# An expert weight ring two deep by matrix, an eleventh early matrix, and reordered ends in a two-layer encoder

## The edit

- Experts 0 to 2 fill the nine slots as before. Expert 3's gate stays in `ahead`; its up matrix goes into a new slot, `wide`, which is the memory of `xn` and `hT` made one buffer, as soon as the router logits are done; its down goes where expert 0's was. Expert 4 takes the rest of expert 0's slots and expert 1's down slot. From expert 5 on, even and odd experts have one slot for each of their three matrices, so expert e takes the slots of e - 2; three ring slots are left out of the cycle until the next layer.
- The down matrix is loaded with rows (p, h, j) in place of (h, p, j): one run of 16 KB for a partition in place of two of 8 KB. To fit it, the gate and up products read columns 4m + 2(q % 2) + {0, 1} in place of a contiguous half.
- At the end of a layer x is put into the sums by TensorE before the last two experts. In the last layer the final gain is spread by TensorE, DVE multiplies by it straight from PSUM, ACT squares from PSUM by quarters, and the scaling and the stores are halved over two engines and two queues.
- At the start the second half of x goes on ACT's queue, the small loads that ACT issued move behind later w_in loads, eight warm-up products run on TensorE, and the lower bounds are computed after the first norm is applied.

```diff
-def third_of(l, g):
-
-    return 2 if g == 2 else slot_of(l, MIX_LOADS + 3 * g) // 3
+def place(l, e, k):
+
+    a = slot_of(l, MIX_LOADS) // 3
+    b = 1 - a
+    if e < DEPTH_E:
+        return 3 * (a, b, 2)[e] + k
+    if e == DEPTH_E:
+        return (AHEAD, WIDE, 3 * a + 2)[k]
+    if e == DEPTH_E + 1:
+        return (3 * a, 3 * a + 1, 3 * b + 2)[k]
+    return ((6, 7, 3 * a + 2), (3 * b, 3 * b + 1, 8))[e % 2][k]
...
-        xn = sb("xn", [P, NT, D])
-        hT = sb("hT", [P, KC, S])
+        wide = sb("wide", [P, SLOT_W])
+        xn = wide[:, 0:NT * D].rearrange("p (t d) -> p t d", t=NT)
+        hT = wide[:, NT * D:SLOT_W].rearrange("p (c s) -> p c s", c=KC)
...
-            yield 2, slot(s0 + 2).rearrange("p (h n) -> p h n", h=2), \
-                wd[l, e, :, :].rearrange("(h p j) d -> p h (j d)", h=2, p=P)
+        def expert_load(l, e, k, s):
+
+            if k < 2:
+                w = (t["w_expert_gate"], t["w_expert_up"])[k]
+                return slot3(s, KC, FE), w[l, e, :, :].rearrange("(p c) f -> p c f", c=KC)
+            return slot(s).rearrange("p (h n) -> p h n", h=2), \
+                t["w_expert_down"][l, e, :, :].rearrange("(p h j) d -> p h (j d)", h=2, p=P)
...
-            for half in range(2):
-                columns = slice(512 * half, 512 * half + 512)
-                sp.dma_start(x[:, :, columns], t["x"].rearrange("b (t p) d -> p (b t) d", p=P)[:, :, columns]).then_inc(s_x[half], 16)
+            sp.dma_start(x[:, :, 0:512], t["x"].rearrange("b (t p) d -> p (b t) d", p=P)[:, :, 0:512]).then_inc(s_x[0], 16)
...
-                def part_in(e, g, k):
-                    _, d, src = list(expert_loads(l, e, 3 * third_of(l, g)))[k]
-                    wait(sp, "down_mm" if k == 2 else "gu_mm", l, e - 2)
-                    sp.dma_start(d, src).then_inc(landed[3 * third_of(l, g) + k], 16)
-
-                def expert_in(e, g):
-                    for k, d, src in expert_loads(l, e, 3 * third_of(l, g)):
-                        wait(sp, "down_mm" if k == 2 else "gu_mm", l, e - 2)
-                        sp.dma_start(d, src).then_inc(landed[3 * third_of(l, g) + k], 16)
-
-                part_in(AHEAD_E, 0, 1)
-                _, d, src = list(expert_loads(l, AHEAD_E + 3, 3 * third_of(l, 0)))[0]
-                wait(sp, "gu_mm", l, 1)
-                sp.dma_start(d, src).then_inc(landed[3 * third_of(l, 0)], 16)
-                part_in(AHEAD_E, 0, 2)
-                for e in range(AHEAD_E + 1, AHEAD_E + 3):
-                    expert_in(e, e % 3)
-                part_in(AHEAD_E + 3, 0, 1)
-                part_in(AHEAD_E + 3, 0, 2)
-                for e in range(AHEAD_E + 4, AHEAD_E + 6):
-                    expert_in(e, e % 3)
-                with sp.Fori(2, (NE - 5) // 3) as i:
-                    for g in range(3):
-                        expert_in(i * 3 + 3 + g, g)
-
+                def part_in(e, k, s, used):
+
+                    wait(sp, used[0], l, used[1])
+                    d, src = expert_load(l, e, k, s)
+                    sp.dma_start(d, src).then_inc(landed[s], 16)
+
+                for e, k, used in ((3, 1, ("logit_mm", NT)), (4, 0, ("gu_mm", 1)), (4, 1, ("gu_mm", 1)), (3, 2, ("down_mm", 1)),
+                                   (4, 2, ("down_mm", 2)), (5, 0, ("gu_mm", 2)), (5, 1, ("gu_mm", 2)), (5, 2, ("down_mm", 3)),
+                                   (6, 0, ("gu_mm", 3)), (6, 1, ("gu_mm", 3)), (6, 2, ("down_mm", 4)),
+                                   (7, 0, ("gu_mm", 6)), (7, 1, ("gu_mm", 6)), (7, 2, ("down_mm", 6))):
+                    part_in(e, k, place(l, e, k), used)
+                if l == DEPTH - 1:
+                    wait(sp, "gu_mm", l, DEPTH_E + 1)
+                    sp.dma_start(fin_row, t["final_norm_g"].rearrange("(o n) -> o n", o=1)).then_inc(s_fin, 16)
+
+                with sp.Fori(1, (NE - 2 - LOOP_E) // 2) as i:
+                    for b in range(2):
+                        for k in range(3):
+                            part_in(i * 2 + (LOOP_E + b), k, place(l, LOOP_E + b, k),
+                                    ("down_mm" if k == 2 else "gu_mm", i * 2 + (LOOP_E + b - 1)))
...
-                for i in (0, 1, 3, 4, 2):
-                    k, d, src = parts[i]
-                    wait(sp, "down_mm" if k == 2 else "gu_mm", l, NE - 4 + i // 3)
-                    sp.dma_start(d, src).then_inc(landed[3 * third_of(l, (g0, g1)[i // 3]) + k], 16)
-                k, d, src = parts[5]
-                wait(sp, "down_mm", l, NE - 3)
-                sp.dma_start(d[:, 0:1, :], src[:, 0:1, :]).then_inc(landed[3 * third_of(l, g1) + k], 16)
+                for e, k in ((NE - 2, 0), (NE - 2, 1), (NE - 1, 0), (NE - 1, 1), (NE - 2, 2)):
+                    part_in(e, k, place(l, e, k), ("down_mm" if k == 2 else "gu_mm", e - 1))
+                wait(sp, "down_mm", l, NE - 2)
+                s = place(l, NE - 1, 2)
+                d, src = expert_load(l, NE - 1, 2, s)
+                sp.dma_start(d[:, 0:1, :], src[:, 0:1, :]).then_inc(landed[s], 16)
                 sp.dma_start(d[:, 1:2, :], src[:, 1:2, :]).then_inc(s_half, 16)
...
-            def gate_up(b, s0, at_ahead=False):
-
-                wg, wu = ahead_gate if at_ahead else slot3(s0, KC, FE), slot3(s0 + 1, KC, FE)
+            def gate_up(b, s):
+
+                wg, wu = slot3(s[0], KC, FE), slot3(s[1], KC, FE)
                 for c in range(KC):
                     for q in range(4):
                         m = pe.matmul(part(HB, b)[32 * q:32 * q + 32, :], hs[:, b, c % 2, c // 2, :],
-                                      (wg, wu)[q // 2][:, c, 256 * (q % 2):256 * (q % 2) + 256],
+                                      (wg, wu)[q // 2][:, c, :].rearrange("p (m j) -> p m j", j=4)[:, :, 2 * (q % 2):2 * (q % 2) + 2],
                                       start=(c == 0), stop=(c == KC - 1))
...
+            def x_to_sums(tt):
+
+                for q in range(4):
+                    pe.matmul(part(SUMS[q], tt), ident, x[:, tt, 256 * q:256 * q + 256], start=False, stop=True,
+                              skip_group_check=True)
...
+                for e in range(OVER_E, NE - 2):
+                    expert(l, e, e % 2, loaded(l, e), gain=e - OVER_E if l == DEPTH - 1 else None)
+                    x_to_sums(e - OVER_E)
...
+            def squares_final():
+
+                for q in range(4):
+                    wait(act, "sum_last", DEPTH - 1, q + 1)
+                    if q == 3:
+                        wait(act, "x_done", DEPTH - 1, 1)
+                    for tt in range(NT):
+                        m = square(part(SUMS[q], tt), spare[:, tt, 256 * q:256 * q + 256], ssq[:, tt, q:q + 1])
+                    inc(m, "squares")
...
+            def out_final():
+
+                wait(act, "rstd_in", DEPTH, 1)
+                for half in range(2):
+                    xs = xn[:, 0, 512 * half:512 * half + 512]
+                    inc(A(xs, xs, ACT.Copy, scale=rstd[:, 0:1]), "yn_in")
+                wait(act, "yn_in", 0, 2)
+                act.dma_start(t["out"][0, 0:P, 512:D], xn[:, 0, 512:D]).then_inc(s_out, 16)
+                wait(act, "xn_in", 0, 2)
+                act.dma_start(t["out"][0, P:2 * P, 512:D], xn[:, 1, 512:D]).then_inc(s_out, 16)
...
-                for q in range(4):
-                    wait(dve, "sum_last", l, q + 1)
-                    xs = x[:, :, 256 * q:256 * q + 256]
-                    inc(V.tensor_tensor(xs, xs, SUMS[q][:, :].rearrange("p (t n) -> p t n", t=NT), ALU.add), "x_done")
-
-            inverse_root(DEPTH, 1, 0, NT, D)
-            dve.wait_ge(s_fin, 16)
-            for tt in range(NT):
-                inc(V.scalar_tensor_tensor(out=xn[:, tt, :], in0=x[:, tt, :], scalar=rstd[:, tt:tt + 1], in1=fin_g,
-                                           op0=ALU.mult, op1=ALU.mult), "xn_in")
...
+                if l < DEPTH - 1:
+                    for q in range(4):
+                        wait(dve, "sum_last", l, q + 1)
+                        inc(V.tensor_copy(x[:, :, 256 * q:256 * q + 256], SUMS[q][:, :].rearrange("p (t n) -> p t n", t=NT)),
+                            "x_done")
+
+            wait(dve, "fin_in", 0, 2)
+            for q in (3, 0, 1, 2):
+                if q == 3:
+                    wait(dve, "sum_last", DEPTH - 1, 4)
+                else:
+                    wait(dve, "squares", DEPTH, q + 1)
+                m = V.tensor_tensor(xn[:, :, 256 * q:256 * q + 256], SUMS[q][:, :].rearrange("p (t n) -> p t n", t=NT),
+                                    fin_g[:, 256 * q:256 * q + 256].unsqueeze(1).broadcast_to([P, NT, 256]), ALU.mult)
+                if q == 3:
+                    inc(m, "x_done")
+            link(m)
+            wait(dve, "squares", DEPTH, 4)
+            inc(V.tensor_reduce(ss, ssq, AX_X, ALU.add), "mean_in")
+            wait(dve, "mean_in", DEPTH, 1)
+            link(V.tensor_scalar(rs0, ss, -0.5 / D, -0.5 * EPS, ALU.mult, ALU.add))
+            wait(dve, "root", DEPTH, 1)
```

(76 more changed lines are left out.)

180 lines of the change are left out of this document (95 added, 85 removed).

## The computation

```python
for l in range(DEPTH):
    h = _rmsnorm(x, attn_norm_g[l])
    x = x + _mixer(h, w_in[l], sink_logits[l], lower_bounds[l], hgrn_norm_g[l],
                   w_up_attn[l], w_up_hgrn[l], w_out[l])
    h = _rmsnorm(x, ffn_norm_g[l])
    y = _hier_moe(h.reshape(B * L, D), w_router_group[l], ...)
    x = x + y.reshape(B, L, D).astype(x.dtype)
return _rmsnorm(x, final_norm_g)
...
# of one expert, on the tokens routed to it
(jax.nn.silu(hb @ w_gate[e]) * (hb @ w_up[e])) @ w_down[e]
```

## Where the time went without the edit

| | us |
|---|---|
| time, median of three (lowest to highest) | 1412.63 (1411.32 to 1413.5) |
| the profiled execution, its own time | 1413.55 |
| its span in the trace | 1411.8 |
| TensorE busy / DVE busy / ACT busy | 1170.3 / 518.0 / 346.6 |
| bytes moved by DMA, mean rate | 468.71 MB, 332 GB/s |
| first product of the mixer begins, layer 0 / layer 1 | 13.04 / 711.42 |
| first two units of w_in in the chain of waits, layer 0 / layer 1 | 15.59 / 13.81 |
| first gate_up begins, layer 0 / layer 1 | 265.22 / 961.83 |
| last gate_up begins, layer 0 / layer 1 | 695.51 / 1386.25 |

### One profiled run, no edit

One profiled execution on the slowest core, in us unless ns is written; L12 is line 12 of the kernel. 1 busy time (PEld: TensorE's weight loads), 2 busy tenths in 40 slices (PEclk: granted clock), 3 DMA queues, 4 the chain that ended last, 5 costly groups with the idle time before them and its releaser, 6 DMA issues.

```text
span 1411.8 us, 26899 instructions
## 1 busy us (share of the span) xinstructions
PE 1170.3 (83%) x11345; PEld 739.1 (52%) x11345; DVE 518.0 (37%) x1185; ACT 346.6 (25%) x980; POOL 4.6 (0%) x11
## 2 busy tenths in 40 slices
PE   7999999898776777776799999998986776777765
PEld 6778886444333333333487888854433333333332
DVE  3563442554232232232345534336432232232323
ACT  2346740122111111111124467111211111111111
POOL 0000000000000000000000000000000000000000
PEclk9999999999898998989999999999999898999998
DMA  9923364699999999999994233558999999999995
GB/s 325 327 90 120 120 238 179 241 425 422 425 425 420 425 425 422 426 424 423 411 383 152 90 128 129 225 232 332 424 424 422 426 426 426 427 425 428 426 423 221
DMA packets 76853, 468.71 MB, mean 332 GB/s; under 512 B 15128, under 2 KB 19408, under 8 KB 43984
## 3 DMA queue, kind: packets, MB, share of 16 engines
q1 hardware_dynamic: 75808, 466.59, 81.2%
q0 software_dynamic: 144, 0.52, 0.1%
q10 hardware_dynamic: 800, 0.07, 0.0%
HBM read 466.12 MB, written 1.05 MB: 331 GB/s over the span
## 4 chain that ended last, share of the span: by engine, by line
PE 52%; DMA 30%; DVE 8%; issue 6%; ACT 2%; SPq 0%; DVEq 0%; ACTq 0%
DMA ring<-in_w_expert_up 22%; PE unit L557 13%; PE score L765 12%; PE unit L554 7%; DMA late<-in_w_expert_up 6%; PE turn L787 4%; DVE yaT L1721 3%; DMA late<-in_w_expert_gate 2%; PE out L708 2%; PE unit L708 2%; PE score L637 1%; PE turn L779 1%; PE score L692 1%; PE unit L680 1%; PE turn L680 1%
## 5 line engine op out<-in xcount | busy, mean ns | idle before, releaser
L765 PE MATMUL score<-ring,qT 128*32 128x256 f32 x2752 | 191.7, 433 | 94.2 <-issue 69.5
L1720 DVE TENSOR_SCALAR yaT<-yaT 64x256 f32<-64x256 f32 x64 | 18.2, 285 | 517.8 <-ACT qT L1197 517.8
L557 PE MATMUL unit<-hT,ring 128*128 128x256 f32 x896 | 199.0, 380 | 0.0
L765 PEld LDWEIGHTS score<-ring,qT 128*32 128x32 f32 x2752 | 109.0, 124 | 170.9 <-issue 112.5
L557 PEld LDWEIGHTS unit<-hT,ring 128*128 128x128 f32 x896 | 168.2, 190 | 24.8 <-issue 3.0
L765 PE MATMUL score<-late,qT 128*32 128x256 f32 x1280 | 96.8, 465 | 60.3 <-issue 42.6
L749 PE MATMUL score<-x,ft 128*32 128x256 f32 x1024 | 130.1, 636 | 5.5 <-issue 5.2
L1196 ACT ACTIVATE yaT<-score 64x256 f32<-64x256 f32 x64 | 24.1, 377 | 420.9 <-PE score L765 420.9
L1721 DVE RECIPROCAL yaT<-yaT 64x256 f32<-64x256 f32 x64 | 111.7, 1745 | 2.2
L765 PEld LDWEIGHTS score<-late,qT 128*32 128x32 f32 x1280 | 52.9, 132 | 102.6 <-issue 88.5
L787 PE MATMUL turn<-ring,ft 128*32 128x256 f32 x1408 | 86.7, 387 | 6.6 <-DMA ring<-in_w_expert_down 0.9
(11 more groups left out here) (238 smaller groups left out, 1341.3 us busy)
## 6 DMA issues: line engine op xcount, KB each, us to landing
ring<-in_w_expert_up SPq DMA_DIRECT2D x44, 2048.0 KB, 38.2
ring<-in_w_expert_gate SPq DMA_DIRECT2D x42, 2048.0 KB, 33.7
ring<-in_w_expert_down SPq DMA_DIRECT2D x42, 2048.0 KB, 37.1
late<-in_w_expert_gate SPq DMA_DIRECT2D x20, 2048.0 KB, 33.5
late<-in_w_expert_up SPq DMA_DIRECT2D x20, 2048.0 KB, 38.0
gate<-in_w_expert_down SPq DMA_DIRECT2D x20, 2048.0 KB, 36.8
ring<-in_w_in SPq DMA_DIRECT2D x19, 2048.0 KB, 19.3
ring<-in_w_out SPq DMA_DIRECT2D x4, 2048.0 KB, 8.7
```

The costliest lines, as they stand in the source:

```text
L557: m = pe.matmul(b[:, 256 * a:256 * a + 256], w[:, c, c0 + P * a:c0 + P * a + P], h[:, c, :], start=(c == 0), stop=(c == KC - 1))
L765: m = pe.matmul(part(HB, b)[32 * q:32 * q + 32, :], hs[:, b, c % 2, c // 2, :], (wg, wu)[q // 2][:, c, 256 * (q % 2):256 * (q % 2) + 256], ...
```

## Measured

The edit saved 1.4% of the run time.

The kernel after takes 1394.57 us (median of four, 1391.4 to 1395.4), the kernel before 1413.07 us beside it: a ratio of 0.9864, 95% interval 0.9843 to 0.9886. The kernels of the experiments are compared with this median of 1394.57 us, which was not measured beside them.

What follows compares the result with a forecast made beforehand. The prediction took the weight stream to bound both expert stages. Savings of 0 (layer 0), 2.4 (layer 1), 2 (tail), 1 (start) and 2 us (rate), about 7 us, gave 1405 us, range 1397 to 1413.

Steps and rivals of the forecast that it cites:

- the forecast's first: Both expert stages: the weight stream bounds them, 14.8 us an expert; only an earlier stream, bubbles and the run's two ends count.
- The eleventh place: Before each layer's first expert is done: expert 3's up matrix streams in idle DMA time, 4.9 us gained per layer.
- the bubble: Expert 4's down load waits for expert 1's down product: about 4 us lost in layer 0, 2.5 us in layer 1.
- The second bubble: Layer 0, where expert 7's gate load waits for expert 5: about 1 us more lost.
- The rate: Weight stream: down matrices in one run per partition make fewer descriptors, perhaps half a per cent, 0 to 4 us, say 2.
- The start: First two units, 15.6 us against 13.8 in layer 1: later small loads may return 1 us.
- The tail: End of the run: add moved to TensorE, squares read from PSUM, scaling split over two engines, about 2 us saved.
- The rival: First experts, both layers: gate-up products half as fast, 3.5 us longer each, ring stalls, about 1425 us; slower given 0.11.

## Looking back

### Why the forecast was right in direction and too small

**The main cause of the measured gain was not in the sum.** The forecast was 1405 us (1397 to 1413), about 7 us less than before; measured were 1394.6 us, 18.5 us less. Of these, 8.5 us come from TensorE's shorter loop over experts, which the two-deep ring made possible: it holds two experts in place of six. With nothing but a loop body of six experts put back, the time went from 1394.6 to 1403.1 us. The stage, from the end of a layer's first gate_up to the start of its last, went from 415.0 us in both layers to 420.5 and 419.7 us, and the loads of program code in it from 10 and 10 packets of 16 KB to 36 and 18 (before: 36 and 17). The step that failed is the forecast's first: that a stage ends when the weight stream does, and so only an earlier stream, its bubbles and the two ends count. It took the stream's length from the weights alone and put the loads of code at nothing, without a reason. A DMA share of 1.01 says that the engines are full; it does not say with what.

How the code costs that much is shown only in part. The table has the time from expert 8's gate_up to expert 28's, and the stops of TensorE over 0.6 us in which nothing it needed was missing, added up over the stage; each cell has layer 0, then layer 1.

| kernel | code packets | experts 8 to 28, us | stops, us |
|---|---|---|---|
| before (body of six, runs of 8 KB) | 36, 17 | 300.4, 296.6 | 15.1, 1.3 |
| after (body of two) | 10, 10 | 293.8, 293.6 | 1.4, 0 |
| after with a body of six | 36, 18 | 299.7, 295.4 | 16.8, 2.9 |
| after with no loop | 30, 30 | 298.4, 297.8 | 5.8, 1.5 |
| after with a body of four | 13, 14 | 295.1, 293.9 | 5.9, 1.9 |
| after with runs of 8 KB | 9, 9 | 295.2, 295.3 | 1.8, 0 |

The bytes of code are 1.0 us of layer 0's 5.5 us with the body of six. Two more ways were seen. The first is weights that land late: with no loop TensorE had no such stop between experts 8 and 28, and this part was still 4.7 and 4.2 us longer. In layer 0 that is three single loads that landed about 1.5 us late, each just behind a code packet and always eight packets apart, and the stream did not win the time back. With the body of six there were four, which make up its 5.9 us, and two of them had no stop near. The second way is the stops, up to 4.4 us at a time with the body of six, with the clock down to 0.50: behind one the queue had no free place and the stream fell to 317 GB/s for 3 us, and in layer 1 the only one lies in a step that was 5.1 us longer, all of that layer's 4.7 us. How the 8.5 us divide between the two ways, and why a late landing comes with every eighth packet, stays open.

That a stop is a wait for code is inferred: the profile names no one that TensorE waited for. But all 20 of them in eight traces end 1.2 to 1.9 us after a packet of code. The kernel with no loop, 1401.8 us, shows that no jump back is needed for the loss.

The 8.5 us were measured inside the new ring. The kernel before, three deep, had the same kind of stops, and took 5.2 and 1.3 us longer over experts 8 to 28 than the kernel after with its runs of 8 KB and a body of two. That is near the 5.9 and 1.8 us that the body of six cost in the new ring, so a short body would probably have been worth much the same in the old one; no run shows it.

**The eleventh place and the bubble.** The forecast was that expert 3's up matrix, loaded early, gains 4.9 us a layer, less a bubble of 5 us in layer 0 and 2.5 us in layer 1, net 0 and 2.4. Measured with the early load taken away: 2.3 us and 2.5 us in the stages (of the latter 0.9 us where the load acts), 4.1 us in the time. The mechanism was right in both layers: the queue waits for expert 1's down product and the stream falls to 303 GB/s for 8 us around 284 us. The size in layer 0 was wrong. From the end of the queued loads, at 286 us, to the end of the wait, at 289.2 us, are 3.2 us and not the 4 us of the forecast, and they came from a trace in which expert 0's down product ran at half clock (3.53 us, after 1.93 us); after, the wait ended 17.1 us behind the first gate_up in place of 18.6, and the bubble was 2.3 us, as in layer 1. The second bubble, forecast as 1 us in layer 0 alone, came in both layers, 0.6 and 0.9 us.

**The rate.** Forecast 2 us in a range of 0 to 4, for down matrices in one run of 16 KB for a partition; with two runs of 8 KB put back the kernel took 1397.3 us, 2.7 us more, and 20 experts took about 1.5 us more in each layer. The size was right.

**The start.** Forecast 1 us, from the slower first two units; measured 3.5 us in the trace and 2.4 us in the median with the old order of loads put back. The term was mis-sized: it looked at what came after the first product, and the gain lay ahead of it. The first product began at 9.48 us in place of 13.04. The second half of x no longer stands ahead of the first weights, and the small loads no longer come beside them; which of the two did it was not taken apart.

**The tail.** Forecast 2 us, measured 2.2 us from the last gate_up to the end, in two traces alone. That agrees, but proves little: with the same code the tail took from 22.7 to 26.5 us in the seven traces of after and its variants. Closer to the change is the part from DVE's first instruction on the sums to the last scaled element, 8.7 us before and 5.6 us after.

**The rival.** Gate and up products that read pairs of columns with a gap were not half as fast: 3.85 us in place of 3.66 for a gate_up at full clock. Nothing in the first experts' pace shows a stall from it.

Taken singly, the four parts that were undone are worth 8.5 (loop), 4.1 (early load), 2.7 (runs) and 2.4 us (start); with the tail's 2.2 that is 19.9 us, against 18.5 measured together. The three smaller ones have intervals that overlap that of the kernel after, so each is known to a few us at best from the times alone. The rate is carried by its 20 experts, alike in both layers, and the start by its first product. For the early load the traces say little more, since one late landing moves a stage by 1.5 us.

### What to carry to other kernels

When DMA engines are full, look at what fills them: count the packets of the instruction queue in the stage that counts, and ask for every loop whether its body can be made shorter. Choose the depths and parities of rings with this in mind: periods of 3 and 2 force a body of 6, periods of 2 and 2 one of 2, and that was worth more here than the buffer that the change was about. A price taken from one trace can hold a piece of half-clock time; compare the same step in both layers before using it. And an idle time before a product is not a stop: look up when its data landed.

### What the runs showed of the hardware

- Code is loaded by the same DMA engines in packets of 16 KB (85 packets, 1.39 MB before). The Trainium skill, in "Runtime: NRT & Kernel Launch", section "Instruction fetch mechanics", describes loads in blocks of 16 KiB through a queue of the engine's own; the packets here agree. It says there that crossing a block's border is mostly hidden, and that kernels prefer full unrolling. Here the measurement decides otherwise: beside a stream of weights at 427 GB/s, the loop written out took 1401.8 us and the body of two 1394.6 us, with TensorE stopped for 5.8 us at the longest with its data there.
- With code packets among the weights, single loads of weights landed about 1.5 us late (steps of 16.2 in place of 14.7 us from one expert to the next), and the steady stream did not win it back.
- A body of four experts stayed held (13 and 14 packets a stage), and so did a body of six in layer 1 (18), while in layer 0 the same body of six was loaded again (36), before and after alike. Why the two layers differ was not found.
- A third of the matrices in runs of 16 KB in place of 8 KB made the stream 0.5% faster (293.7 against 295.2 us for 20 experts).
- TensorE's clock fell from 1.00 to 0.50 while it stood still (idle from 433.8 us, 0.50 from 437 us), and a down product just behind another stop took 3.64 us in place of 1.93.
